# The last normalisation step of a differential-attention unit: a whole product of ones with the squares, and 1/rms on ScalarE over 128x512

**Profile.** The page is one execution under the profiler, slowest core; times in us unless marked ns, Lnnn a source line. Parts: engine busy times, 40 slices in busy tenths (PEclk is TensorE's granted clock), DMA queues, the critical chain, the costliest instruction groups (busy, mean ns, idle before and its releaser), DMA issues.

```text
span 1862.8 us, 26572 instructions; the slowest of 8 cores (1845.3 to 1862.8 us)
## 1 busy us (share of the span) xinstructions
PE 1689.9 (91%) x9747; PEld 739.0 (40%) x9747; DVE 958.7 (51%) x1294; ACT 1046.3 (56%) x1413; POOL 160.4 (9%) x180
## 2 busy tenths in 40 slices
PE   5998899787777599999999999998989999999998
PEld 1665555334333222232222222233664444444443
DVE  2233468648987524544554334237545553455544
ACT  1345677435644598868888888871334441254411
POOL 0100010111111000000000000000003330022200
PEclk8999999899988799989999999998999999999999
DMA  9955171221000381121110000007449993387712
GB/s 266 182 162 175 18 97 12 67 72 39 26 21 21 106 219 46 49 88 37 55 46 1 1 1 1 1 24 207 148 88 107 118 109 84 113 80 74 73 68 91
DMA packets 180509, 148.74 MB, mean 80 GB/s; under 512 B 112417, under 2 KB 160161, under 8 KB 179874
## 3 DMA queue, kind: packets, MB, share of 16 engines
q0 software_dynamic: 118608, 40.92, 20.0%
q1 hardware_dynamic: 59698, 104.03, 17.7%
q10 hardware_dynamic: 2080, 2.10, 0.4%
HBM read 160.14 MB, written 27.79 MB: 101 GB/s over the span
## 4 chain that ended last, share of the span: by engine, by line
PE 76%; DVE 10%; issue 5%; ACT 5%; DMA 2%; SPq 1%; POOL 0%; DVEq 0%; ACTq 0%; POOLq 0%
PE ps L1599 13%; PE ps L2029 8%; PE ps L2010 8%; PE ps L1573 8%; PE ps L2018 8%; PE ps L151 5%; PE ps L1605 4%; PE ps L440 4%; PE ps L1800 3%; PE ps L993 3%; DVE adas L1662 2%; PE ps L418 1%; PE ps L402 1%; DMA wab<-w_ada 1%; PE ps L1540 1%
## 5 line engine op out<-in xcount | busy, mean ns | idle before, releaser
L1643 ACT ACTIVATE PT<-ps 128x1024 bf16<-128x1024 f32 x512 | 501.3, 1020 | 96.7 <-PE ps L1573 78.1
L1599 PE MATMUL ps<-PT,vA 128*128 128x512 bf16 x1024 | 315.5, 388 | 6.7 <-DVE o L1688 6.6
L1573 PE MATMUL ps<-qT,kT 64*128 64x512 bf16 x1024 | 202.0, 392 | 5.8 <-DVE y L1399 4.4
L2010 PE MATMUL ps<-h2T,wgb 128*128 128x512 bf16 (+1 forms) x880 | 163.4, 337 | 1.3 <-DVEq L65 1.1
L2029 PE MATMUL ps<-wfob,actT 128*128 128x512 bf16 x704 | 156.3, 386 | 7.5 <-DVE actT L2080 7.5
L2018 PE MATMUL ps<-h2T,wub 128*128 128x512 bf16 x704 | 159.1, 379 | 1.4 <-DMA wub<-w_ffn_in 1.4
L1573 PEld LDWEIGHTS ps<-qT,kT 64*128 64x128 bf16 x1024 | 49.3, 93 | 186.3 <-issue 186.1
L2010 PEld LDWEIGHTS ps<-h2T,wgb 128*128 128x128 bf16 x880 | 76.2, 97 | 90.2 <-issue 2.8
L2050 ACT ACTIVATE facc<-facc 128x1024 f32<-128x1024 f32 x44 | 46.5, 1057 | 116.5 <-DVE facc L2069 116.5
L1599 PEld LDWEIGHTS ps<-PT,vA 128*128 128x128 bf16 x1024 | 59.7, 98 | 128.0 <-issue 128.0
L2029 PEld LDWEIGHTS ps<-wfob,actT 128*128 128x128 bf16 x704 | 69.7, 99 | 94.1 <-issue 13.8
(11 more groups left out here) (332 smaller groups left out, 2465.9 us busy)
## 6 DMA issues: line engine op xcount, KB each, us to landing
xt<-x SPq DMA_DIRECT2D x48, 512.0 KB, 6.0
wab<-w_ada SPq DMA_DIRECT2D x22, 1024.0 KB, 17.0
wgb<-w_ffn_in POOLq DMA_DIRECT2D x44, 256.0 KB, 4.8
wub<-w_ffn_in POOLq DMA_DIRECT2D x44, 256.0 KB, 5.6
x1s<-x1t SPq DMA_DIRECT2D x16, 512.0 KB, 6.2
xr<-x1s SPq DMA_DIRECT2D x16, 512.0 KB, 3.5
out<-ot SPq DMA_DIRECT2D x16, 512.0 KB
wfob<-w_ffn_out POOLq DMA_DIRECT2D x22, 256.0 KB, 6.5
```

The source lines that it names most:

```text
L1573: ins = pe.matmul(pb[2 * (n % 2) + sub][:, :], lhsT=kT[prt, h, kt * 128:(kt + 1) * 128], rhs=qT[prt, h, qg * 512:(qg + 1) * 512], start=Tr ...
L1599: pe.matmul(bank(sub, u)[:, :], lhsT=vA[:, kt, h * 128:(h + 1) * 128], rhs=PT[i % NPT][:, sub * 512:(sub + 1) * 512], start=kt == 0, stop= ...
L1643: act.activation(out=PT[i % NPT][:], in_=ps[:, b:b + 1024], func=AF.Exp, scale=0.125)._wait_ge(sc_ok.s, sc_ok.at(n)).then_inc(pt_ok.s, 1)
L2010: ins = pe.matmul(pb[k % 2][:, 0:r1 - r0], lhsT=wgb[wj][:, kc, :], rhs=h2T[:, kc, t0 - 1 + r0:t0 - 1 + r1], start=kc == 0, stop=kc == 7)
```

**Old kernel.**

- time, median of 3: 1867.15 us (1867.09 to 1868.26)
- profiled execution: 1863.89 us, span of its slowest core (core 6) 1862.8 us
- spans of the eight cores: 1845.3 to 1862.8 us
- PE / ACT / DVE busy in the span: 91% / 56% / 51%
- attention's value products (PE, L1599): from 645.5 to 1251.3 us of the span
- chain that ended last: PE 76%, DVE 10%, ACT 5%
- DVE per unit on the mean (L1697) and on the diagonal matrix (L1698): 0.16 us and 0.69 us
- PE's wait for DVE's copies at a unit's start (L1599 <- L1688): 6.6 us over 15 waits

**Task.**

```python
def diff_attention(q, k, v, lam, lam_init, subln_w):
    def block(q_blk):
        sc = jnp.einsum('bqhd,bkhd->bhqk', q_blk, k).astype(jnp.float32) * scale
        p = jax.nn.softmax(sc, axis=-1).reshape(b, ATT_HEADS, 2, Q_BLOCK, s)
        a = p[:, :, 0] - lam * p[:, :, 1]
        return jnp.einsum('bhqk,bkhe->bqhe', a.astype(v.dtype), v)
    o = lax.map(block, qb)
    ...
    o = rmsnorm(o, subln_w) * (1.0 - lam_init)

def rmsnorm(x, w):
    xf = x.astype(jnp.float32)
    y = xf * lax.rsqrt(jnp.mean(xf * xf, axis=-1, keepdims=True) + EPS)
    return (y * w.astype(jnp.float32)).astype(x.dtype)
```

**Change tried.** Before, four pairs of small products (squares as weights, one column of ones) put the mean square of each query on partitions, DVE scales it and adds epsilon, ACT takes Ln and Exp over 128x4, DVE spreads the result over a diagonal matrix 128x4x128, and one product of ones with it broadcasts 1/rms to all partitions. After, one product of the 128x128 ones with the squares (128x512 f32) gives the sum of squares on every partition at once; ACT takes Ln (with scale 1/128 and epsilon as bias) from PSUM into a new SBUF tile `rb` of 128x512 and Exp over the same, and DVE multiplies by `rb`. The PE step at tile 23 is gone; ACT's step stays behind tile 19.

```diff
     def epi(u, k):
...
-        elif k == 2:
-            pe.wait_ge(sq_ok.s, sq_ok.at(u))
-            for qi in range(4):
-                ins = pe.matmul(aux[:, qi:qi + 1], lhsT=sq[:, qi * 128:(qi + 1) * 128], rhs=c.ONES[:, 0:1], start=True, stop=True)
-            ins.then_inc(ms_mm.s, 1)
         else:
-            pe.matmul(aux[:, :], lhsT=c.ONES, rhs=dg4[:].rearrange("p a b -> p (a b)"), start=True, stop=True)._wait_ge(dg_ok.s, dg_ok.at(u)).then_inc(rb_mm.s, 1)
+            pe.matmul(aux[:, :], lhsT=c.ONES, rhs=sq[:], start=True, stop=True)._wait_ge(sq_ok.s, sq_ok.at(u)).then_inc(ms_mm.s, 1)
...
-            if u > 0 and kt in (4, 9, 16, 23):
-                epi(u - 1, (4, 9, 16, 23).index(kt))
+            if u > 0 and kt in (4, 9, 16):
+                epi(u - 1, (4, 9, 16).index(kt))
...
         def rstd(u):
-            act.activation(out=rs4[:], in_=rs4[:], func=AF.Ln)._wait_ge(ms_ok.s, ms_ok.at(u)).then_inc(a_ln.s, 1)
-            act.activation(out=rs4[:], in_=rs4[:], func=AF.Exp, scale=-0.5)._wait_ge(a_ln.s, a_ln.at(u)).then_inc(a_rs.s, 1)
+            if u > 0:
+                act.wait_ge(at_ok.s, at_ok.at(u - 1))
+            act.activation(out=rb[:], in_=bank(3, u + 1)[:, :], func=AF.Ln, scale=1.0 / 128, bias=epsc[:, 0:1])._wait_ge(ms_mm.s, ms_mm.at(u)).then_inc(a_ln.s, 1)
+            act.activation(out=rb[:], in_=rb[:], func=AF.Exp, scale=-0.5)._wait_ge(a_ln.s, a_ln.at(u)).then_inc(a_rs.s, 1)
...
-            dve.tensor_scalar(out=rs4[:], in0=aux[:, 0:4], scalar1=1.0 / 128, scalar2=EPS, op0=ALU.mult, op1=ALU.add)._wait_ge(ms_mm.s, ms_mm.at(u)).then_inc(ms_ok.s, 1)
-            dve.tensor_tensor(out=dg4[:], in0=c.ident.unsqueeze(1).to_broadcast([128, 4, 128]), in1=bc3(rs4[:], 4, 128), op=ALU.mult)._wait_ge(
-                a_rs.s, a_rs.at(u)).then_inc(dg_ok.s, 1)
-            dve.scalar_tensor_tensor(out=attT[:, h, qg * 512:(qg + 1) * 512], in0=o1[:], scalar=c.sub8[:, 0:1], in1=aux[:, :], op0=ALU.mult,
-                                     op1=ALU.mult)._wait_ge(rb_mm.s, rb_mm.at(u)).then_inc(at_ok.s, 1)
+            dve.scalar_tensor_tensor(out=attT[:, h, qg * 512:(qg + 1) * 512], in0=o1[:], scalar=c.sub8[:, 0:1], in1=rb[:], op0=ALU.mult,
+                                     op1=ALU.mult)._wait_ge(a_rs.s, a_rs.at(u)).then_inc(at_ok.s, 1)
...
         pe_tile(0)
         c.last_epi(2)
-        c.last_epi(3)
```

More of the change, by code:

```diff
@@ L1453, in attention @@
     r1 = m.sb("r1", [128, 512], F32); r2 = m.sb("r2", [128, 512], F32)
-    sq = m.sb("sq", [128, 512], F32); dg4 = m.sb("dg4", [128, 4, 128], F32)
-    rs4 = m.sb("rs4", [128, 4], F32)
+    sq = m.sb("sq", [128, 512], F32); rb = m.sb("rb", [128, 512], F32)
+    epsc = m.sb("epsc", [128, 1], F32)
     oh = m.sb("oh", [128, 16], F32); ah = m.sb("ah", [128, 4], F32); sqh = m.sb("sqh", [128, 4], F32); rsh = m.sb("rsh", [128, 4], F32)
@@ L1467, in attention @@
     sc_ok = sig("scores"); pt_ok = sig("probs"); pv_rd = sig("probs_used"); o_cp = sig("o_copied")
-    bc_mm = sig("bcast_mm"); rc_ok = sig("recip_ok"); sq_ok = sig("sq_ok"); ms_mm = sig("ms_mm"); ms_ok = sig("ms_ok")
-    a_ln = sig("att_ln"); a_rs = sig("att_rstd"); dg_ok = sig("diag_ok"); rb_mm = sig("rstd_mm"); at_ok = sig("att_ok")
+    bc_mm = sig("bcast_mm"); rc_ok = sig("recip_ok"); sq_ok = sig("sq_ok"); ms_mm = sig("ms_mm")
+    a_ln = sig("att_ln"); a_rs = sig("att_rstd"); at_ok = sig("att_ok")
     h_pv = sig("halo_pv"); h_cp = sig("halo_copied"); h_sq = sig("halo_sq")
@@ L1526, in pool_prog @@
             pool.memset(sel[i % 2][32 * i:32 * i + 1, :], 1.0)._wait_ge(init.s, init.at(2 + i)).then_inc(init.s, 1)
+        pool.memset(epsc[:], EPS)._wait_ge(init.s, init.at(6)).then_inc(init.s, 1)
         pool.wait_ge(c.ssm_ev.s, c.ssm_ev.at(16))
-        pool.memset(attT[:, :, 2048:NQ], 0.0)._wait_ge(init.s, init.at(6)).then_inc(attz.s, 1)
+        pool.memset(attT[:, :, 2048:NQ], 0.0)._wait_ge(init.s, init.at(7)).then_inc(attz.s, 1)
         wov = c.wout_d.rearrange("(kc p) n -> p kc n", p=128)
@@ L1606, in pv_mm @@
                 ins.then_inc(pv_rd.s, 1)
-        pe.wait_ge(init.s, init.at(6))
+        pe.wait_ge(init.s, init.at(7))
         pe.wait_ge(c.y_g.s, c.y_g.at(16))
@@ L1711, in attention @@
     c.NU = NU
-    c.old = old + c.older + [s.close(n) for s, n in ((init, 7), (attz, 1), (sc_ok, N), (h_pv, 1), (h_sq, 1), (h_ms, 1), (h_me, 1), (h_ln, 1), (h_rs, 1))]
+    c.old = old + c.older + [s.close(n) for s, n in ((init, 8), (attz, 1), (sc_ok, N), (h_pv, 1), (h_sq, 1), (h_ms, 1), (h_me, 1), (h_ln, 1), (h_rs, 1))]
     c.old16 = old16 + [s.close(n) for s, n in [(x, 1) for x in k_in + v_in + q_in] + [(qh_in, 4)] + [(x, 8) for x in w_in]] + c.kv_done
```

**Outcome.** The kernel needs nearly the same time, 0.25% less.

The kernel after the change took 1864.79 us (median), the one before on the same occasions 1868.24 us: a ratio of 0.9975 (95% interval 0.9965 to 0.9985), or 4.7 us less (2.8 to 6.5 us). The medians are of all executions, the ratio of the fast ones alone, without those in which a die took longer at a lower granted clock. The sign was right, the gain half of what was forecast.

The account below looks back on a forecast made before the run. PE was taken to bound the attention; -15 us of PE work, +6 us from ACT's longer operations and -1 us at the last unit's end gave -10 us, 1857 us, 8 times in 10 between 1850 and 1863.5 us.

Parts of the forecast that it names:

- What leaves PE: Each attention unit's end: small matmuls and broadcast out, one f32 product in; 1.0 us less per unit, 15 us over 15.
- What ACT takes back: Each unit's end: Ln and Exp over 128x512 delay the next exponential, so PE waits; 0.4 us a unit, 6 us in all.
- The forecast stop of 0.3 us: At the score product after Ln and Exp: PE stops about 0.3 us for the late exponential.
- The further 0.1 us forecast at the tile behind: One tile after that stop: PE perhaps loses 0.1 us more, since ACT needs 1.0 us a tile and PE hardly more.
- That nothing later in the unit presses on ACT: Rest of the unit: with tile 23's step, ACT's time to catch up, gone, nothing later presses on ACT; no size given.
- What VectorE's earlier end sets off: Unit's end inside the attention: the 0.85 us of DVE work removed is off PE's path; no effect of its earlier end forecast.
- The end of the last unit: Bare chain from squares to output: 0.85 us of DVE and a product go, about 0.6 us of ACT comes; 1 us won.
- The sum: Whole kernel: PE's saving, ACT's payback and the last unit's end, -15 + 6 - 1 = -10 us, giving 1857 us.
- The way to the other side: Attention units: ACT, once late, stays at PE's pace; every added microsecond, up to 1.1 a unit, falls on PE; near 1868 us.

Follow-up runs that it names:

- the kernel before with early blocks: The kernel before with VectorE's two w_ada sums moved ahead of the unit end's last operation, so two blocks set out before the border row's scores; ratio 1.0003.

**Why the prediction was half right.**

**The main cause.** The change gained 4.7 us (0.25%) and not the forecast 10 us, because two things took back what PE saved. PE's work per attention unit fell by 1.0 us, as forecast. But ACT's longer Ln and Exp took 0.67 us of it back in every unit, where 0.4 us had been forecast: with Ln and Exp shortened to 128x4 (1/rms then left out for all but four queries of a unit) a unit took 36.12 instead of 36.79 us. And VectorE, done earlier, freed its buffers earlier, so that two 1 MB weight blocks set out into the loading of PE's instructions, which cost 2.8 us once (median of the cores), where nothing had been forecast. This was in the unit that also holds the border row, the one query outside the 2048, with 256 small score products: with the two blocks held back alone it took 49.75 instead of 52.6 us.

**What leaves PE: right.** The forecast was 1.0 us a unit: eight small matmuls and a broadcast product out, one f32 product of 128x512 in. The new product took 1.02 us in the trace. With ACT's part as short as before, a unit took 36.12 us against 37.10 us in the later units before the change, 0.98 us, and 37.22 us in the earlier ones, 1.10 us.

**What ACT takes back: right mechanism, wrong size.** The forecast was 0.4 us a unit, the measured price 0.67 us, or 4 us more over 15 units. The size of two steps was wrong. The length of an ACT operation on 128x512 was taken as 0.5 us from a group of the page marked "(+1 forms)", whose mean mixes two shapes. Asked by form, the trace of before gives (count, busy us and mean ns of one, then idle time):

```profile
L2043 ACT ACTIVATE fraw<-ps 128x512 f32<-128x512 f32 x88 | 51.7, 589 | 42.1 <-PE ps L2010 42.1
L2043 ACT ACTIVATE fraw<-ps 128x1 f32<-128x1 f32 x22 | 3.7, 166 | 0.0
```

It is 0.59 us, and Ln with its bias and Exp took 0.68 and 0.63 us. The next exponential so starts 0.92 us later than before behind the start of Ln (1.26 instead of 0.34 us), where 0.83 us had been forecast. And the way from ACT to PE was left out: in a regular unit after the change (core 7) the exponential that PE needs starts at 976.86 us and ends 1.02 us later, at 977.88 us; the score product starts at 978.11 us, 0.23 us behind that. The forecast stop of 0.3 us with these 0.09 and 0.23 us makes 0.62 us, and by 0.62 us that score product came late (1.81 us behind the score product before it, where the same pair stands 1.19 us apart elsewhere). The further 0.1 us forecast at the tile behind did not come.

The Trainium skill, "ScalarE: Activation LUTs", section "Rules for kernel authors", gives about 0.3 us for an operation with a pointer as bias and 0.83 ns for each element. By that, as an estimate, Ln over 512 takes 0.72 us; the trace has 0.68 us.

**That nothing later in the unit presses on ACT: right.** After Ln and Exp, ACT runs 15 exponentials without an idle gap and PE does not stop again until the unit's end.

**What VectorE's earlier end sets off: not seen.** The forecast put the VectorE work that goes at nothing, as off PE's path. It is off that path, but VectorE's sums over `w_ada` follow the unit's end in program order, and each sum done frees a buffer for the next block. The end of a unit came earlier by more than the 0.85 us of VectorE's own work, as its last operation no longer waits for PE's step at tile 23: by 5.4 us, as the blocks' start shows. They set out 2.6 us ahead of the border row's 256 small products instead of 2.8 us behind their start. PE's stop among them grew from 1.6 us to 4.0 us (medians of the cores; 6.8 us on the worst, under 2 us on two cores), and the time at 1.2 GHz around it from 13.6 to 17.1 us. The unit took 1.7 us more than before, where it should have gained.

That PE's instructions are loaded in blocks while it runs is also in the Trainium skill, "Runtime: NRT & Kernel Launch", section "Instruction fetch mechanics": blocks of 16 KiB over a queue of the engine's own, at a cost "mostly hidden". The trace agrees with the size (packets of 16,384 bytes on one queue). It does not agree that the cost is hidden here: with no other transfer beside them the stop was still 1.3 to 2.15 us.

**The end of the last unit: right.** Forecast 1 us, measured 1.3 us (20.6 to 19.3 us from the last softmax-sum product to the last output operation). The chain there after the change, where each operation waits for the one above it:

```profile
1264.43 1.13 PE L1544 MATMUL ps<-sq,cm 128*128 128x512 f32 x2 [0.59 <-DVE sq L1695]
...
1265.59 0.69 ACT L1629 ACTIVATE rb<-ps,epsc 128x512 f32<-128x512 f32 x1 [18.91 <-PE ps L1544]
1266.31 0.63 ACT L1630 ACTIVATE rb<-rb 128x512 f32<-128x512 f32 x1
1266.97 0.75 DVE L1696 SCALAR_TENSOR_TENSOR attT<-o,sub,rb 128x512 bf16<-128x512 f32 x1 [2.60 <-ACT rb L1630]
```

**The sum.** Forecast -15 + 6 - 1 = -10 us. Measured in the traces: -4.5 us in the 14 other units (-0.43 or -0.31 us in nearly every one), +1.7 us in the border row's unit, -0.5 us at the two ends of the attention, -1.3 us in the last unit's end: -4.6 us. With the two blocks held back the attention took 598.95 us, 6.1 us less than before, and the last unit's end 1.1 us less: -7.2 us, inside the forecast's range. The stage behind the attention took 3.3 us longer in the profile of the changed kernel than in the one before, which is no term of the forecast; whether the change brought it is not shown.

**The way to the other side**, that every added microsecond of ACT falls on PE and nothing is gained, did not come: the operations grew by 0.9 us in sum, 0.20 and 0.20 us to 0.68 and 0.63 us, and 0.67 us of it reached PE.

**What to carry to other kernels.**

Work moved from the bounding engine to one that is 85% busy beside it is not free: count how far the second engine may fall behind before the first one waits (here 0.3 us, with two score buffers: ACT came 0.92 us later and PE lost 0.62 us), and price its operations by their own shape, never by a group that mixes forms. An engine off the critical path that gets faster frees buffers earlier: look up which transfers hang on it, and what they will run beside. A stretch of hundreds of tiny matmuls can wait for the loading of its instructions, as the 256 here did; keep large transfers out of it.

**What the runs showed of the hardware.**

- Data transfers delay the loading of PE's instructions: among 256 products of 64x1, PE stood still 1.3 to 2.15 us with no transfer beside them and 1.4 to 6.8 us in sum with 2 MB sent out ahead of them (medians of the cores 4.0 us in the changed kernel and in the kernel before with early blocks), and went on 1.1 to 1.6 us after an instruction block had landed. The granted clock fell from 2.4 to 1.2 GHz around these products and the stop, and stayed there for 10 to 20.5 us in sum, most of it with PE at work again.
- Behind the attention, six of eight cores of the changed kernel's profile show a granted clock of 0.81 of full for 6 to 15 us, and behind that one or two stretches at 1.2 GHz that the other two cores lack. On these six, the time from the last `attT` operation to the last product of the norm behind the output projection was 106.1 to 110.9 us, on the other two 104.4 and 104.7 us, and on seven of eight cores of the kernel before 104.1 to 104.2 us. None of the five other profiles shows 0.81, not even that of the changed kernel with the blocks held back, whose PE program is the same; but single cores of three of them (one of the kernel before, two with the short Ln and Exp, three of the kernel before with early blocks) took 106.6 to 109.3 us there too. What brought it is open, and how much of the measured time it is in other executions no trace shows.
